# Transposing the second norm's rows by DMA instead of on TensorE

**Trace summary.** One profiled execution on the slowest core, in us unless ns is written; L12 is line 12 of the kernel. 1 busy time (PEld: TensorE's weight loads), 2 busy tenths in 40 slices (PEclk: granted clock), 3 DMA queues, 4 the chain that ended last, 5 costly groups with the idle time before them and its releaser, 6 DMA issues.

```text
span 1291.4 us, 18598 instructions; the slowest of 8 cores (1284.6 to 1291.4 us)
## 1 busy us (share of the span) xinstructions
PE 1221.8 (95%) x6352; PEld 584.6 (45%) x6352; DVE 513.5 (40%) x966; ACT 424.7 (33%) x729; POOL 483.9 (37%) x501
## 2 busy tenths in 40 slices
PE   2588999999999999999999999999999999999997
PEld 0244444444444455555444444444444444444444
DVE  5556567776222267776116333510000450000145
ACT  2364443222111157777422222343310123331012
POOL 1368000100100078886644222266640236662012
PEclk8789999999999999999999999999999999999999
DMA  9949900964833310001781223995445459746223
GB/s 170 205 135 219 165 1 1 131 98 66 131 46 53 47 37 2 2 1 34 105 170 53 98 99 71 195 176 91 73 71 93 106 145 188 118 66 97 41 99 123
DMA packets 86157, 123.27 MB, mean 95 GB/s; under 512 B 4656, under 2 KB 69168, under 8 KB 86064
## 3 DMA queue, kind: packets, MB, share of 16 engines
q0 software_dynamic: 67632, 70.26, 38.1%
q1 hardware_dynamic: 16128, 43.69, 10.5%
q10 hardware_dynamic: 2304, 8.13, 1.5%
HBM read 175.54 MB, written 16.78 MB: 149 GB/s over the span
## 4 chain that ended last, share of the span: by engine, by line
PE 85%; DMA 7%; DVE 3%; POOL 2%; issue 2%; ACT 1%; DVEq 0%; SPq 0%; POOLq 0%; ACTq 0%
PE PS L482 81%; DMA ring<-w_in 6%; DMA X<-x_pre 1%; PE PS L883 1%; PE PS L770 1%; PE PS L790 1%; PE PS L781 1%; PE PS L782 1%; POOL ring L1704 0%; PE PS L551 0%; POOL Z L1728 0%; PE PS L746 0%; POOL rstd L1709 0%; PE PS L757 0%; PE PS L743 0%
## 5 line engine op out<-in xcount | busy, mean ns | idle before, releaser
L482 PE MATMUL PS<-X,ring 128*128 128x512 bf16 x2560 | 568.7, 380 | 6.0 <-ACT scr L1136 4.5
L482 PEld LDWEIGHTS PS<-X,ring 128*128 128x128 bf16 x2560 | 250.0, 98 | 305.8 <-issue 10.8
L482 PE MATMUL PS<-ring,Z 128*128 128x512 bf16 (+1 forms) x912 | 205.1, 379 | 5.6 <-DMA ring<-w_in 2.8
L482 PEld LDWEIGHTS PS<-ring,Z 128*128 128x128 bf16 x912 | 89.3, 99 | 110.4 <-issue 12.2
L1656 DVE TENSOR_TENSOR AR<-PS,G_t 128x512 f32<-128x512 f32 x16 | 11.1, 692 | 294.9 <-PE PS L482 294.9
L482 PE MATMUL PS<-Y,ring 128*128 128x512 bf16 x512 | 123.2, 386 | 5.1 <-DVE Y L1463 2.8
L1234 ACT ACTIVATE scr<-PS 128x512 f32<-128x512 f32 x128 | 76.3, 598 | 140.7 <-PE PS L482 130.8
L482 PE MATMUL PS<-ring,X 128*128 128x512 bf16 x512 | 117.8, 379 | 0.9 <-DVE AR L1514 0.2
L482 PE MATMUL PS<-ring,Y 128*128 128x512 bf16 (+1 forms) x528 | 113.6, 373 | 0.0
L1846 POOL TENSOR_TENSOR Z<-scr 128x512 bf16<-128x512 f32 x64 | 66.4, 1041 | 38.8 <-ACT scr L1234 38.7
L1846 POOL TENSOR_TENSOR Y<-scr 128x512 bf16<-128x512 f32 x64 | 66.7, 1042 | 36.8 <-ACT scr L1234 36.6
(11 more groups left out here) (182 smaller groups left out, 1332.2 us busy)
## 6 DMA issues: line engine op xcount, KB each, us to landing
ring<-w_ff POOLq DMA_DIRECT2D x32, 1024.0 KB, 8.9
ring<-w_in POOLq DMA_DIRECT2D x17, 1024.0 KB, 22.8
ring<-w_ada POOLq DMA_DIRECT2D x12, 1024.0 KB, 12.9
scr<-x_main SPq DMA_DIRECT2D x23, 512.0 KB, 8.3
scr<-h1s SPq DMA_DIRECT2D x32, 256.0 KB, 4.0
y<-scr ACTq DMA_DIRECT2D x15, 512.0 KB, 4.2
h1s<-scr SPq DMA_DIRECT2D x12, 512.0 KB, 6.6
scr<-x_pre SPq DMA_DIRECT2D x8, 512.0 KB, 13.5
```

What stands on the lines that cost most here:

```text
L482: return pe.matmul(out, lhsT, rhs, start=k == 0, stop=k == last)
```

**Old kernel.**

| | us |
|---|---|
| median of 3 runs (1292.42 to 1294.44) | 1293.6 |
| profiled execution | 1292.94 |
| its span (slowest core) | 1291.4 |
| TensorE busy, matmuls | 1221.8 (95%) |
| VectorE / ScalarE / GpSimd busy | 513.5 / 424.7 / 483.9 |
| chain of waits that ended last: TensorE / DMA | 85% / 7% |
| TensorE transposes at L883, between 767.3 and 861.2 | 128 |
| share of the transfer engines busy, 808 to 828, 828 to 848, 848 to 868 | 0.98, 1.09, 1.05 |

**Computes.**

```python
h = h + g1 * jnp.einsum('bsd,de->bse', merged, w_o[l])
# ---- channel mixer: squared-ReLU MLP ----
u2 = _rmsnorm(h, norm2_w[l]) * (1.0 + sc2) + sh2
hid = jnp.square(jax.nn.relu(jnp.einsum('bsd,df->bsf', u2, w_ff1[l])))
h = h + g2 * jnp.einsum('bsf,fd->bsd', hid, w_ff2[l])
return _rmsnorm(h, final_norm_w)
```

**Modification.** The 16 groups of TensorE transposes go. SyncE turns each scaled tile by two DMA transposes (four channel groups each) straight into X, two tiles after the tile's `o_step`; ScalarE and VectorE then apply scale and shift in place in X, at the places in their order where they evicted before, and now wait for the whole block of four tiles (8 DMAs, 128 on the semaphore).

```diff
+                def o_turn(t):
+                    w.wait_ge(s_y2g, 8 * (t // 4) + 8)
+                    w.wait_ge(s_osc, t + 1)
+                    for h in range(2):
+                        sp.dma_start_transpose(out=X[:, 4 * h:4 * h + 4, t * 128:(t + 1) * 128], in_=o_xs(t)[:, h, :]).then_inc(ot[t // 4], 16)
+
                 for t in range(16):
                     o_store(t)
+                    if t >= 2 and t % 2 == 0:
+                        o_turn(t - 2)
+                        o_turn(t - 1)
                     if t + 8 < 16:
...
-                w.wait_ge(s_osc, 15)
+                o_turn(14)
+                o_turn(15)
...
-                def o_tpart(g, kp):
-                    b = 6 + kp % 2
...
-                    for kk in range(2):
-                        for ti in range(4):
-                            w.wait_ge(s_osc, 4 * g + ti + 1)
-                            i = pe.transpose(ptb[b][:, kk * 512 + ti * 128:kk * 512 + (ti + 1) * 128],
-                                             blk(o_xs(4 * g + ti), 2 * kp + kk), ident[:, :])
-                    i.then_inc(s_oT, 1)
...
-                    if t >= 6:
-                        o_tpart((t - 6) // 4, (t - 6) % 4)
...
-                        if g % 2 == 1 and mb == 0 and n_pend < len(PEND):
-                            o_tpart(*PEND[n_pend])
-                            n_pend += 1
...
                 def o_tpart(g, kp):
-                    w.wait_ge(s_oT, 4 * g + kp + 1)
+                    w.wait_ge(ot[g], 128)
                     w.wait_ge(s_vm, 32)
-                    for kk in range(2):
-                        k = 2 * kp + kk
-                        u_evict(6, kk, X[:, k, g * 512:(g + 1) * 512], k, 16, 24, s_oaT)
+                    for k in (2 * kp, 2 * kp + 1):
+                        u = X[:, k, g * 512:(g + 1) * 512]
+                        act.activation(out=u, in_=u, func=AF.Identity, scale=mT[:, 16 + k:17 + k], bias=mT[:, 24 + k:25 + k]).then_inc(s_oaT, 1)
...
                 def o_tpart(g, kp):
-                    w.wait_ge(s_oT, 4 * g + kp + 1)
...
+                    w.wait_ge(ot[g], 128)
+                    w.wait_ge(s_vm, 32)
+                    for k in (2 * kp, 2 * kp + 1):
+                        u = X[:, k, g * 512:(g + 1) * 512]
+                        dve.tensor_scalar(out=u, in0=u, scalar1=mT[:, 16 + k:17 + k], scalar2=mT[:, 24 + k:25 + k], op0=ALU.mult,
+                                          op1=ALU.add).then_inc(s_ovT, 1)
```

More of the change, by code:

```diff
@@ L196, in build_program @@
         s_om, s_osq, s_ovr, s_ors, s_osc = sem("o_mm"), sem("o_squared"), sem("o_var"), sem("o_rstd"), sem("o_scaled")
-        s_oT, s_oaT, s_ovT = sem("o_transposed"), sem("o_u_act"), sem("o_u_dve")
+        ot = [sem("o_turned%d" % i) for i in range(4)]
+        s_oaT, s_ovT = sem("o_u_act"), sem("o_u_dve")
         ol = [sem("o_landed%d" % i) for i in range(10)]
@@ L915, in pe_program @@
                     o_step(t)
-                n_pend = 0
                 for mb in range(2):
@@ L944, in pe_program @@
                                 if mb == 0:
-                                    w.wait_ge(s_oaT, 16) if tt == 0 else w.wait_ge(s_ovT, 16)
+                                    w.wait_ge(s_qk, 16) if tt == 0 else w.wait_ge(s_ye, 16)
                                 else:
@@ L1584, in o_tpart @@
                 def o_tpart(g, kp):
-                    w.wait_ge(s_oT, 4 * g + kp + 1)
-                    for kk in range(2):
-                        k = 2 * kp + kk
-                        u_evict(7, kk, X[:, k, g * 512:(g + 1) * 512], k, 16, 24, s_ovT)
+                    w.wait_ge(ot[g], 128)
[4 more added lines that the diff above has]
+                                          op1=ALU.add).then_inc(s_ovT, 1)
                 def o_step(t, b):
@@ L1844, in pool_program @@
                             w.wait_ge(s_om, 32)
-                            w.wait_ge(s_oT, 16 if g else 1)
+                            w.wait_ge(ot[3 if g else 0], 128)
                         pool.tensor_tensor(out=hid(f, tb2 * 512, (tb2 + 1) * 512), in0=r, in1=r, op=ALU.mult).then_inc(s_hq, 1)
```

**After the run.** The kernel now needs 0.95% more time.

The changed kernel took 1305.9 us (median of 4 runs, 1304.41 to 1306.44) beside 1293.24 us (1292.42 to 1294.44) for the kernel before: ratio 1.0095, 95% interval 1.0078 to 1.0113. It is 12.7 us slower.

What follows compares the result with a forecast made beforehand. TensorE was taken to bound the kernel from the mixer's last projection into the MLP's first matmuls. The sum was 1293.6 - 7.4 + 1.5 = 1287.7 us, predicted as 1288 us, range 1284 to 1303.

Steps and rivals of the forecast that it cites:

- The gain: Mixer's last projection into the MLP's first matmuls: 16 transpose groups leave TensorE, 0.46 us each, 7.4 us, all on the path.
- The places: Two places short of time: ScalarE's need of tiles 10 and 11's block after tile 14's square, the last block after ReLU six.
- held there some 5 us: ScalarE after the square of tile 14: waits some 5 us, delaying the scaling of tiles 14 and 15 to about 847.
- the 1 to 2 us: Last block at the MLP's start: late transposes most likely cost TensorE 1 to 2 us, 1.5 in the sum.
- The rival: DMA transposes, say 3 us each in series, bring the last two blocks 15 to 20 us late: 1303 us; slower: 0.33.
- The slack of six banks: Last block: TensorE, six banks in hand, needs the seventh ReLU only about 20 us after the MLP's start, near 859.

**Why the prediction was wrong.**

**The main cause.** The kernel got 12.7 us slower because the DMA transposes of the last two blocks run at the same time as four 1 MB weight loads. There, they take 11.5 to 14.4 us to land (medians of the eight cores) instead of 2.5 and up to 7.5 us each to issue instead of 1.24. ScalarE, which needs the third block of four tiles in the middle of its program, is held for 23 to 29 us, and TensorE, six banks ahead, stands for 14.5 to 20.7 us. With those four loads issued some 18 to 30 us later, and nothing else changed, ScalarE's wait for that block was 1.1 to 1.4 us and the kernel took 1286.3 us beside 1291.4 for the kernel before on the same chip.

**The gain was right.** The prediction took 0.46 us of TensorE for each of 16 groups of transposes, 7.4 us together, from the spacing of the ReLUs. On core 0 ten groups less brought the MLP's start forward by 4.5 us, and with only the first two blocks turned by DMA the kernel was 3.6 us faster (1287.8 beside 1291.4), for 3.7 us by that price.

**The places were right.** The prediction named two points short of time: ScalarE's use of the third block after the square of tile 14, and of the last block after the sixth ReLU. The first is where it stopped.

**The step that failed is the size of ScalarE's wait: "held there some 5 us".** It was taken from one number, 10.0 us for a 512 KB store to land, as if the transposes behind it took no more. It measured 23 to 29 us, and so the 1 to 2 us that the sum gave TensorE for late transposes, put at the last block, came as 14.5 to 20.7 us at the third. Two things were left out. First, the issue: a transpose is not posted and forgotten. Four took 5.0 us of SyncE's time even in a quiet stretch, and 13.8 and 20.2 us beside the loads, one after the other, so that on core 1 the last of the eight for this block was issued 23 us after ScalarE had begun to stand. Second, the pieces: the store moves 512 KB in long rows, the transposes move 128 KB as over 500 packets under 512 bytes each (17,408 more such packets for 32 transposes). Plain copies of the same bytes in runs of 256 bytes, which leave the rows unturned, were nearly as bad, 1300.2 us beside 1291.4 with TensorE standing for 12.0 to 13.8 us. In runs of 1024 bytes they were issued without delay, TensorE stood for about 4 us, and the kernel took 1292.0 us beside 1291.7. The Trainium skill, on the page "DMA: Bandwidth & Descriptors", section "Queues, rings and completion order", says that each transfer engine takes turns between its queues packet by packet. What these copies show would fit that, if a queue with small packets gets fewer bytes in its turns; the taking of turns itself is seen in no trace here.

**The rival was named, with the wrong mechanism and nearly the right time.** The prediction gave 1303 us, the end of its range, to transposes that run one after another and several times slower than a copy of the same bytes; the 1305.9 us measured lie beyond even that. One after another they went. But a quiet transpose lands in 2.5 us and a copy in 2.3, and beside the loads in 11.5 to 14.4 and 10.6 to 11.5 us. That the times come near each other is luck. The Trainium skill ("Advanced Engine Details and Errata", section "X-Bar Transpose (TRN2)") holds that transposing DMAs are as fast as regular ones; the quiet landing times agree, the issue doesn't quite (5.0 to 6.2 us for four transposes, 2.6 to 4.0 for four copies). The loss came from the neighbours, and the table of the kernel before had the transfer engines at 0.98 to 1.09 of their time exactly there.

**The slack of six banks was counted at the last block only.** There ScalarE is six ReLUs into its work, and the prediction gave TensorE about 20 us. At the third block no ReLU has run, and the six banks are full after six groups, 10.5 us from the MLP's start. So of 25.4 us that ScalarE waited on core 0, 16.8 reached TensorE. Left out of the sum was also what standing costs afterwards. TensorE came back at a granted clock of 0.50 for 4 us, which is about 2.1 us more.

**Tried besides.** With two 512 KB stores that stood ahead of the third block's last transposes moved behind them the kernel still took 1302.1 us beside 1291.4, so these stores were not it. With the loads moved behind the last transpose altogether, TensorE waited for ScalarE for 2.1 us at most, but for a weight chunk for up to 4.9 us, and the kernel took 1289.7 us beside 1291.7.

**What stays open.** Why TensorE stands for 20.7 us on one core and 14.5 to 16.8 on the others; on that core the weight loads landed in 24.4 us and not 17.3 to 19.6. How the loss divides between the held-up issue and the slow landing, as the runs moved both together. And what holds the issue: the runs show that it takes the loads and the small pieces, not the mechanism.

**What to carry to other kernels.**

A transfer's price is that of its stretch: before moving work from a busy engine to DMA, look at the share of the transfer engines in the windows where it will run, and at what else is queued there. Here the same change is worth 3.6 us for the two blocks outside the weight loads and costs some 16 us for the two inside (12.7 + 3.6). Size a new transfer by its pieces and by its issue time, not by the bytes of the nearest large copy, and multiply by how many stand one behind the other before the consumer. And a wait put in the middle of an engine's program holds everything behind it, so ask what stands there, here every ReLU.

**What the runs showed of the hardware.**

- The issue of a DMA transpose of 128x512 bf16 on SyncE took 1.24 us (median) in a quiet stretch and up to 7.48 us beside the weight loads. It is not a wait for a semaphore: four in a row took 20.22 us, and only every second one has such a wait ahead of it, so that two of 7.48 and two of 1.24 us would make 17.4 at most. Plain copies of 128 KB in 256-byte runs were held as well (9.4 us for four, 2.6 to 4.0 in a quiet stretch), those in 1024-byte runs not (2.5 to 3.4 us for four).
- Beside 1 MB weight loads, a 128 KB transpose took longer to land (11.5 to 14.4 us) than a 512 KB store in the same stretch (8.9 to 10.1 us).
- After 16.78 us of standing, TensorE's granted clock was 0.50 (1.2 GHz) for 4 us and 1.00 (2.4 GHz) within 6 us. After 3.8 to 4.2 us of standing, in the run with 1024-byte copies, it was 0.50 to 0.67 for 4 us on four cores as well: a short stand cost nearly as much clock as the long one.
